# Gated delta rule of a decoder trunk: half-width updates in the block inverse, and the next round's norms and decay made between its levels

## The edit

- The four rounds are written out instead of looped, and each engine's list is ordered anew. `cst`, `vS`, and the mask of `DT` with `strict` are gone; factors are read from `gt` directly.
- **Spreads by group.** The factor matmuls go in groups of 4 blocks (one chunk), each into one of the banks 1, 3, 5 in turn, followed by one DVE instruction over 128x512 (four of 128x128 for the decay, `CUM`). Round 0 makes its eight groups ahead. The groups of round r+1 are made inside round r: at most one behind each level's X (`behind_x`: this round's `QG` twice, then `KN`, `KB` of the next) and one behind each D (`behind_d`: `CUM`, `QN` of the next). The exponential of the decay (ACT, 128x512) goes with them.
- **Levels on halves.** X, E's update and D's update are made for the half of the columns that changes: matmuls with 128 weight columns and 64 moving columns, all 8 blocks in one bank (X in bank 0, E in bank 2, D in bank 4), ACT copies 128x512 into the strided half of `X_` and clears the other half (`clear`, one more ACT instruction of 128x512 per level), DVE subtracts 128x512 each. E's update comes before D's and has its own semaphore step, so the next X waits for E only, and the next E's update for D. The first `E_` and `D_` are a copy of `ident` from POOL (`refill`) with two DVE instructions of 128x512 each.
- POOL no longer makes B(1) (DVE does, in two instructions of 128x512) but makes `vb` (before: DVE L1229).
- `pe_fox_values`: two calls in the opening, then one in each level. `pe_fox_turn` moves between the solve and the recurrence.
- **Recurrence.** State times `qg` is issued ahead of the wait for `vn`; the state's update and the output are separate groups with semaphore steps of their own.
- Semaphores of the samples' softmax stages are merged (`by_dve`, `by_pe`); the instructions stay.

The diff, cut to PE's list, ACT's and DVE's level loop, and POOL's list:

```diff
+            for group in spread_of(0):
+                spread(group)
+            for r in range(ROUNDS):
+                pe.wait_ge(gd["pre"], 8 if r == 0 else all_spread(r - 1))
+                if r:
+                    pe.wait_ge(gd["uc"], 2 * r)
+                each(lambda x: mm(P01[:, x, :], kn[:, x, :], kb[:, x, :], start=True, stop=True), "p")
+                if r:
+                    pe.wait_ge(gd["oc"], 2 * r)
+                each(lambda x: nc.tensor.transpose(P45[:, x, :], kn[:, x, :], ident[:]), "p")
+                if r:
+                    pe.wait_ge(gd["s"], 1 + 2 * r)
                 each(lambda x: mm(P23[:, x, :], kn[:, x, :], qn[:, x, :], start=True, stop=True), "p")
+                pe.wait_ge(gd["lt"], 2 * r + 1)
+                each(lambda x: nc.tensor.transpose(P01[:, x, :], LT[:, x, :], ident[:]), "p")
+                pe.wait_ge(gd["ac"], 3 * r + 1)
+                each(lambda x: nc.tensor.transpose(P45[:, x, :], big[:, 8 + x % HA, tokens(r, x // HA)], ident[:]), "p")
...
+                for q in range(2):
+                    pe_fox_values(pe, r, 0, q)
                 for s in range(1, 7):
+                    pe.wait_ge(gd["ed"], 13 * r + 2 * s - 1)
...
+                    each(lambda x: mm(bank_half1(0, x, s), B_[s % 2][:, x, :], half1(E_, x, s, 1), start=True, stop=True), "x")
...
+                    spread(behind_x(r)[s - 1])
+                    pe.wait_ge(gd["xc"], 6 * r + s)
+                    pe.wait_ge(gd["ed"], 13 * r + 2 * s)
+                    each(lambda x: mm(bank_half1(2, x, s), D_[:, x, :], half1(X_, x, s, 1), start=True, stop=True), "e")
                     if s < 6:
+                        each(lambda x: mm(bank_half1(4, x, s), X_[:, x, :], half1(D_, x, s, 0), start=True, stop=True), "e")
+                    pe_fox_values(pe, r, *V_BEHIND[s - 1])
+                    spread(behind_d(r)[s - 1])
...
                 each(lambda x: mm(P23[:, x, :], kbg[:, x, :], E_[:, x, :], start=True, stop=True), "u")
-                pe.wait_ge(gd["uc"], i * 2 + 2)
+                each(lambda x: mm(P01[:, x, :], E_[:, x, :], vb[:, x, :], start=True, stop=True), "u")
+                pe_fox_turn(pe, r)
+                pe.wait_ge(gd["uc"], 2 * r + 1)
                 for a in range(2):
...
                     for x in hs:
+                        mm(bank4(5)[:, x % 4, :], S_[:, x % 4, :], qg[:, x, :], start=(x == hs[0]), stop=False)
+                    pe.wait_ge(gd["vn"], 2 * r + a + 1)
+                    each(lambda x: mm(bank4(2)[:, x % 4, :], kd[:, x, :], vn[:, x, :], start=True, stop=True), "su", hs)
+                    each(lambda x: mm(bank4(5)[:, x % 4, :], vn[:, x, :], AT[:, x, :], start=False, stop=(x == hs[-1])), "o", hs)
```

```diff
                 for s in range(1, 7):
+                    act.wait_ge(gd["x"], 6 * r + s)
+                    copy(half(X_, s, 1), bank_half(0, s)).then_inc(gd["xc"], 1)
+                    if s < 6:
+                        act.wait_ge(gd["e"], 11 * r + 2 * s)
+                        clear(s + 1)
+                    decays(behind_d(r)[s - 1])
...
                 for s in range(1, 7):
+                    take(behind_x(r)[s - 1])
+                    dve.wait_ge(gd["e"], 11 * r + 2 * s - 1)
+                    dve.wait_ge(gd["ed"], 13 * r + 2 * s)
+                    vv.tensor_tensor(half(E_, s, 1), half(E_, s, 1), bank_half(2, s), ALU.subtract).then_inc(gd["ed"], 1)
                     if s < 6:
+                        dve.wait_ge(gd["e"], 11 * r + 2 * s)
+                        vv.tensor_tensor(half(D_, s, 0), half(D_, s, 0), bank_half(4, s), ALU.subtract).then_inc(gd["ed"], 1)
+                    take(behind_d(r)[s - 1])
```

```diff
+            refill()
+            for r in range(ROUNDS):
+                pool_fox_values(pool, r)
+                pool.wait_ge(gd["ac"], 3 * r + 1)
+                if r:
+                    pool.wait_ge(gd["su"], 2 * r)
+                g.tensor_tensor(split(kbg), split(ktok), per_token(G_BE, r), ALU.mult).then_inc(gd["kb"], 1)
+                g.tensor_tensor(split(kd), split(ktok), per_token(G_KD, r), ALU.mult).then_inc(gd["kb"], 1)
+                for s in range(2, 7):
+                    if s == 2:
+                        pool.wait_ge(gd["ac"], 3 * r + 2)
+                        pool.wait_ge(gd["ed"], 13 * r + 1)
+                    else:
+                        pool.wait_ge(gd["x"], 6 * r + s - 2)
+                    g.tensor_tensor(B_[s % 2], L_, over8(lev[:, s, :]), ALU.mult).then_inc(gd["b"], 1)
+                    if s == 3:
+                        pool.wait_ge(gd["ac"], 3 * r + 3)
+                        g.tensor_tensor(split(vb), split(vtok), per_token(G_B, r), ALU.mult).then_inc(gd["kb"], 1)
```

More of the change, by code:

```diff
@@ L1073, in build @@
         Q8 = 2 * HA * P
+        ROUNDS = QT // 2
         def quad(buf, n):
             return part(buf, n * Q8, 2 * HA, P)
-        kn, kb, qn, qg, vS, ktok, vb, kbg = (quad(hTf, n) for n in range(8))
-        kd, DT, AT, LT, L_, E_, D_ = (quad(wk, n) for n in range(7))
-        X_, B_, u_, wT, vn = DT, (LT, kn), kb, L_, D_
-        S_ = part(wk, 7168, HA, P)
-        cst = part(wk, 7680, 2, 11, 4)
-        P01, P23, P45, P67 = (psf[:, 1024 * n:1024 * n + 1024].rearrange("p (x n) -> p x n", n=P) for n in range(4))
@@ L1085, in cc @@
-        def cc(kind, x):
-            return cst[:, x // HA, kind, x % HA:x % HA + 1]
-        def per_token(kind):
-            return cst[:, :, kind, :].rearrange("p a (h n) -> p a h n", n=1).to_broadcast([P, 2, HA, P])
+        w_quads = part(w.rearrange("p a b c -> p (a b c)"), 0, 2 * Q8)
+        kn, kb, qn, qg, vn, ktok, vb, kbg = (quad(hTf, n) for n in range(8))
+        kd, X_, AT, LT, L_, E_, D_ = (quad(wk, n) for n in range(7))
+        DT, B_odd = (quad(w_quads, n) for n in range(2))
@@ new lines, in behind_d, with all_spread @@
+        def behind_d(r):
+            nxt = [(kind, r + 1, a) for kind in (CUM, QN) for a in range(2)] if r + 1 < ROUNDS else []
+            return (nxt + [None] * 6)[:6]
+        GROUPS = spread_of(0)
+        for _r in range(ROUNDS):
+            for _a, _d in zip(behind_x(_r), behind_d(_r)):
+                GROUPS += [g for g in (_a, _d) if g]
+        N_GROUP = {g: n for n, g in enumerate(GROUPS)}
+        def all_spread(r):
+            return 1 + max(N_GROUP[g] for g in spread_of(0) + [g for q in range(r + 1) for g in behind_x(q) + behind_d(q) if g])
@@ new lines, in spread @@
+            def spread(group):
+                if group is None:
+                    return
+                kind, r, a = group
+                n = N_GROUP[group]
+                to = bank4(1 + 2 * (n % 3))
+                if n >= 3:
+                    pe.wait_ge(gd["pre"], n - 2)
+                for h in range(HA):
+                    ins = mm(to[:, h, :], cc(KIND[kind], r, 4 * a + h).to_broadcast([P, P]),
+                             (upper if kind == CUM else ident)[:, :], start=True, stop=True)
+                ins.then_inc(gd["bc"], 1)
@@ new lines, in act_gdn, with clear, decays @@
+            copy = lambda out, src: nc.scalar.activation(out, src, ACT.Copy)
+            def clear(s):
+                shape = [P, 2 * HA * 64 >> s, 1 << s]
+                nc.scalar.activation(half(X_, s, 0), ones[:, 0:1].rearrange("p (y r) -> p y r", r=1).to_broadcast(shape),
+                                     ACT.Copy, scale=0.0)
+            def decays(group):
+                if group is not None and group[0] == CUM:
+                    a = group[2]
+                    act.wait_ge(gd["pre"], N_GROUP[group] + 1)
+                    nc.scalar.activation(DT[:, 4 * a:4 * a + 4, :], DT[:, 4 * a:4 * a + 4, :], ACT.Exp).then_inc(gd["ex"], 1)
@@ L1204, in dve_gdn, with take @@
             link = S["dve"].link
+            def take(group):
+                if group is None:
+                    return
+                kind, r, a = group
+                n = N_GROUP[group]
+                bank = bank4(1 + 2 * (n % 3))
+                dve.wait_ge(gd["bc"], n + 1)
+                if kind == CUM:
+                    for h in range(HA):
+                        ins = vv.scalar_tensor_tensor(out=DT[:, 4 * a + h, :], in0=bank[:, h, :], scalar=cc(G_GC, r, 4 * a + h),
+                                                      in1=neg_ji[:], op0=ALU.subtract, op1=ALU.add)
+                else:
+                    to, lo = {KN: (kn, 4), QN: (qn, 0), KB: (kb, 4), QG: (qg, 0)}[kind]
+                    ins = vv.tensor_tensor(to[:, 4 * a:4 * a + 4, :], big[:, lo:lo + 4, tokens(r, a)], bank, ALU.mult)
+                ins.then_inc(gd["pre"], 1)
```

301 lines of the change are left out of this document (148 added, 153 removed).

## The program it belongs to

```python
lmat  = where(strict, einsum('id,jd->ij', kb, kc) * decay, 0)      # kb = k * beta, decay = exp(gc_i - gc_j), causal
t_inv = inverse(eye + lmat)                                        # unit lower triangular
u = t_inv @ (v * beta);  w = t_inv @ (kb * exp(gc))
a_qk = where(causal, (q @ k.T) * decay, 0)
def step(s, ...):                                                  # chunk after chunk
    v_new = u_i - w_i @ s
    o_i   = (q_i * exp(g_i)) @ s + a_i @ v_new
    s     = s * exp(g_last) + (k_i * exp(g_last - g_i)).T @ v_new
```

## The kernel as it stood

| | us |
|---|---|
| median of 3 runs | 4378.6 (4378.32 to 4379.95) |
| the profiled execution, its own time | 4383.36 |
| its span | 4381.8 |
| PE busy | 3797.5 (87%) |
| DVE busy | 1671.5 (38%) |
| POOL busy | 1296.2 (30%) |
| ACT busy | 701.2 (16%) |
| mean granted TensorE clock | 0.923 of full |

### Profiler output for the unedited kernel

How to read it: one execution, slowest core, us unless ns; L and a number is a source line. 1 busy time by engine, 2 the same in 40 slices (tenths; PEclk the granted TensorE clock), 3 DMA queues, 4 the chain that set the end, 5 groups by cost and what they waited for, 6 DMA issues and landing times.

```text
span 4381.8 us, 56464 instructions
## 1 busy us (share of the span) xinstructions
PE 3797.5 (87%) x22341; PEld 3455.7 (79%) x22341; DVE 1671.5 (38%) x1617; ACT 701.2 (16%) x1030; POOL 1296.2 (30%) x723
## 2 busy tenths in 40 slices
PE   6988899677768798889999998992878789999997
PEld 5766666566668697789999998942878689999997
DVE  1035488533324205242312234998311524122232
ACT  1024311111101103020101112122111212010010
POOL 1000122211104041334444444600313134444442
PEclk9899999688878898899999999995999899999998
DMA  1000145522221232311111111100141411111111
GB/s 70 29 20 0 59 150 162 104 76 77 77 110 44 67 115 91 130 39 45 47 48 44 48 48 44 48 0 2 39 149 61 165 39 39 45 47 48 45 47 58
DMA packets 77633, 282.26 MB, mean 64 GB/s; under 512 B 9113, under 2 KB 9386, under 8 KB 74066
## 3 DMA queue, kind: packets, MB, share of 16 engines
q1 hardware_dynamic: 53282, 170.22, 12.8%
q0 software_dynamic: 24240, 110.42, 7.5%
HBM read 256.88 MB, written 24.77 MB: 64 GB/s over the span
## 4 chain that ended last, share of the span: by engine, by line
PE 67%; issue 12%; DVE 12%; ACT 3%; DMA 2%; POOL 2%; SPq 1%; DVEq 1%; POOLq 0%; ACTq 0%
PE ps L464 45%; PE ps L448 3%; PE ps L509 1%; DVE wk L939 1%; PE ps L1482 1%; DVE la L427 1%; DMA w_raw<-wallb 1%; PE ps L1147 1%; PE ps L644 1%; DVE la L1854 1%; DVE h_lo L421 1%; PE ps L663 1%; PE ps L1134 1%; PE ps L1510 1%; DVE wk L941 1%
## 5 line engine op out<-in xcount | busy, mean ns | idle before, releaser
L292 POOL TENSOR_TENSOR w_hi<-w_raw,ones 128x1024 fp32r<-128x1024 f32 x192 | 466.2, 2428 | 1265.0 <-PE ps L464 1215.3
L464 PE MATMUL ps<-h_hi,w_hi 128*128 128x344 f32 x3072 | 662.8, 325 | 61.6 <-DVE h_lo L421 33.1
L464 PE MATMUL ps<-h_lo,w_hi 128*128 128x344 f32 x3072 | 658.0, 323 | 0.0
L464 PE MATMUL ps<-h_hi,w_lo 128*128 128x344 f32 x3072 | 654.5, 322 | 0.0
L464 PEld LDWEIGHTS ps<-h_hi,w_hi 128*128 128x128 f32 x3072 | 523.3, 191 | 67.8 <-issue 49.8
L293 POOL TENSOR_TENSOR w_lo<-w_raw,w_hi 128x1024 fp32r<-128x1024 f32 x192 | 558.7, 2910 | 15.1
L464 PEld LDWEIGHTS ps<-h_lo,w_hi 128*128 128x128 f32 x3072 | 526.0, 191 | 0.0
L464 PEld LDWEIGHTS ps<-h_hi,w_lo 128*128 128x128 f32 x3072 | 517.6, 190 | 0.0
L448 PE MATMUL ps<-hT,w 128*128 128x344 f32 x1152 | 340.9, 459 | 4.7 <-ACT wk L999 2.1
L464 PE MATMUL ps<-a_lo,w_hi 128*128 128x344 f32 x1536 | 325.9, 320 | 0.0
L464 PE MATMUL ps<-a_hi,w_hi 128*128 128x344 f32 x1536 | 325.8, 320 | 0.0
(11 more groups left out here) (419 smaller groups left out, 4320.8 us busy)
## 6 DMA issues: line engine op xcount, KB each, us to landing
w_raw<-wallb SPq DMA_DIRECT2D x224, 512.0 KB, 3.5
xT<-kpool POOLq DMA_DIRECT2D x128, 256.0 KB, 3.2
xT<-vpool SPq DMA_DIRECT2D x128, 256.0 KB, 2.9
xT<-cmk POOLq DMA_DIRECT2D x16, 1024.0 KB, 5.3
w<-wall SPq DMA_DIRECT2D x14, 1024.0 KB, 5.0
x_spill<-xT POOLq DMA_DIRECT2D x2, 4128.0 KB, 19.4
xT<-x_spill POOLq DMA_DIRECT2D x2, 4128.0 KB, 14.2
xT<-cmv POOLq DMA_DIRECT2D x8, 1024.0 KB, 5.4
```

Of the source, the lines that this page charges most:

```text
L292: S["pool"].link(nc.gpsimd.tensor_tensor(w_hi[:, s], w_raw[:, s], one, ALU.mult))
L464: ins = nc.tensor.matmul(ps[:, 3 * (j % 2) + n, 0:N3], wt[:, j % 2, k, :], src[:, k, n * N3:(n + 1) * N3], start=(k == 0 and n_pass == 0), ...
```

## Forecast, written ahead of the run

No engine fills a round of 109.25 us; hand-overs bound it. Start 827.4, four rounds 271.3 and clock loss 10 end the rule at 1108.7, 146.7 less: 4383.4 becomes 4236.7, the median 4.8 lower, 4232; range 4205 to 4305.

## Measured

New time over old: 0.968, so faster.

The changed kernel takes **4236.6 us** (median of 4 runs, 4234.8 to 4242.0) against 4378.5 for the kernel before on the same chip (4 runs, 4368.1 to 4380.0): a ratio of **0.968**, interval 0.9665 to 0.9701. The profiled execution took 4234.8 with a span of 4233.1. 4232 was forecast, with a range of 4205 to 4305.

The account below looks back on a forecast made before the run.

Parts of the forecast that it names:

- Ahead of the rounds: Before round 0: PE starts about 816.6; eight factor groups and the cold start take 10.8, so round 0 begins at 827.4.
- Opening, 8.4 + 0.25: Start of each round: PE's matmuls and two values calls take 8.4, DVE's work hidden; 0.25 added for a page wait.
- Half-width matmuls save nothing on PE: X, E and D groups in the levels: 64 moving columns cost PE the same as 128, 1.78 per 16 records.
- Rival 3: Levels: narrow matmuls are faster after all, 0.056 a record, six levels 31.7, total 4172; chance 0.04.
- Levels, 8.26 each and 46.8 for six: Rounds 0 to 2: 8.26 with two spreads, 7.37 for level 5, 5.6 for level 6, 0.8 for the decay's exponential.
- Solve and recurrence, 13.5: End of each round: solve, turn and two recurrence chunks take 13.5, against 22.0 before.
- A round, 68.9: Each of rounds 0 to 2: 8.4 + 0.25 + 46.8 + 13.5 = 68.9 against 109.25 before.
- The last round, 64.6 + 10: Last round: 64.6 with nothing to prepare, plus 10, half of some 20 possible loss at half clock.
- The rule's end: Last PE record of the delta rule: 827.4 + 271.3 + 10 = 1108.7 instead of 1255.4.
- What follows, unchanged: Everything after the rule starts from the same event and takes as long as before; merged semaphores cost nothing.
- Rival 1: Levels of all rounds: clock flickers, half the level time at 1.2 GHz, 19 a round, total 4298; chance 0.12.
- rival 2: Whole rule: half clock for good, levels 84.8, slower than before at 4398; chance 0.06.
- Rival 4: Page ring: work does not overlap as written, pages a level late, 5 a level, 4332; 0.12 including other new waits.

Follow-up runs that it names:

- e8: e6 with nothing halved: ACT copies and DVE subtracts 128x1024, no clearing copies; 4250.6 us, ratio 0.9706.
- e6: Changed kernel with all ten spreads in each round's own opening and X, E and D computed over all 128 columns; 4237.8 us, ratio 0.968.
- e7: Changed kernel with the edits of e2 and e3 together; 4214.8 us.
- e3: Changed kernel with POOL's kbg and kd moved behind B(2), and B(2) behind the first D; 4231.9 us, ratio 0.9673.
- e0: The changed kernel run again, unedited; 4236.5 us, ratio 0.9686.
- e2: Changed kernel plus four unread full-width matmuls behind X in the last round's levels 3 to 6; 4215.2 us, ratio 0.9626.
- e5: Changed kernel with all ten spreads in each round's own opening, X, E and D still over 64 columns; 4368.2 us, ratio 0.9979.
- e1: Changed kernel with 32 moving columns for 64 in X, E and D, inverse left uncomputed; 4313.8 us, one run.
- e4: Changed kernel with D's update ahead of E's again; 4238.0 us, ratio 0.9686.
- e9: The kernel of e7 once more with more runs; 4212.0 us.

## Afterwards

### Why the prediction was right, point by point

By the profiled execution, 4234.8 against 4236.7 forecast for it; by the medians, 4236.6 against 4232. The mechanism held: the gain is waiting removed, and e8 has 127 of the 142 without any half width. Two terms were off by some 10 each, in opposite directions. The steps, in their order:

- **Ahead of the rounds.** PE starts when `cst` and `vS` are gone: the gates are made at 813.7, 10.8 of cold start and eight groups were forecast, 9.9 measured (round 0 begins at 823.6). Right. The start itself is 2.9 earlier than my 816.6. That is no effect of the change: over the traces of the changed kernel and its variants the gates are ready anywhere from 811.8 (e6) to 818.3 (e7), with the same instructions ahead of them; the 816.5 of before lies within.
- **Opening, 8.4 + 0.25.** Measured 8.2, 8.1, 8.9 and 8.9 from the first matmul to X. The size held, one step failed: "AT, two halves of B(1) and D's start ... hidden, with 0.9 to spare", for which I took 0.69 each. L1346 and L1357 stretch to 2.43 and 2.74 beside POOL, the spare is gone and 0.71 + 0.59 stand on PE. e3 shows that it is POOL's presence. What tells these two from most others is where their operands lie: L1346 and L1357 read two tiles in SBUF, while a DVE instruction with one operand in PSUM keeps its 0.69 beside POOL (L1329 at 982.57 in the kernel after, POOL from 981.66 on). The Trainium skill states this ("SBUF — State Buffer", section Who interferes with whom): a DVE instruction with two SBUF inputs contends with a GpSimd instruction that reads SBUF, one with at most one does not. The trace agrees, and it was there to be read before predicting.
- **Half-width matmuls save nothing on PE.** Right: 1.73 from E to D at 64 columns and 1.71 at 32 (behind a spread), 1.84 at 64 and 1.89 at 128 (behind a wait). Rival 3 (groups of 0.9) is out. The price of 1.78 for 128 columns was a misreading: it runs from the first matmul record of D (1093.64) to the first weight load of E (1095.42), while E's first matmul record starts at 1.89, as in e6:

```profile
1095.53 1.95 PE L1156 MATMUL ps<-wk 128*128 128x128 f32 x16
```

  Over a level the small errors cancel (values 1.00 for 1.07, D to values 1.88 for 1.78). The table of the Trainium skill that the prediction held against itself ("TensorE: Matmul & The Clock Gate", section Back-to-back issue gap) is for the gap of a matmul by itself: the same section says that in a stream of weight loads and matmuls both set the spacing. Read so, it does not speak for rival 3. The traces fit that: 0.11 a record at 32, 64 and 128 columns, each with its own weight load.
- **Levels, 8.26 each and 46.8 for six.** 8.29, and 47.6, 47.0, 47.0. The 0.8 for the decay's exponential did not appear: DVE needs 1.13 where I bounded it by 1.5, and ACT is done when X's last result comes. In its place the first level of a round is longer, 9.2 to 9.8 for 8.29; 0.6 of it is the wait for the stretched DVE instruction, and with POOL moved (e3) it is 8.5 and 8.6 in rounds 2 and 1.
- **Solve and recurrence, 13.5.** From 948.09 to 961.59 in the kernel after: 13.5. Strided halves at 0: 0.60 on ACT and 0.69 on DVE, right.
- **A round, 68.9.** 69.3, 68.7, 69.4.
- **The last round, 64.6 + 10.** Wrong by 11: it took 85.7. The mechanism was right (levels of 64-column matmuls without the spreads can lose the clock); the mis-sized term is "I take half of it, 10". The loss was near the whole that I had worked out, some 20 (5.2 in each of the four levels without a spread): 62.2 - 43.4 = 18.8 in this execution, 11.0 in that of e0, 21 by the medians against e2. A level at 0.50 takes 13.25, where I had 12.6 at most. In e0's trace the loss was about the half that I took; by the medians it is the whole. The Trainium skill would have taken none (the same page, section Why this matters for your kernels: no long idle gaps). Here that rule is not enough: in the levels of e5 that lose the clock PE never pauses for more than 1.52 at a time.
- **The rule's end.** 1108.7 forecast, 1116.6 measured: -3 from the start, -1 from the cold start, +1 from three rounds, +11 from the last.
- **What follows, unchanged.** Wrong by 10 in the lucky direction, which is why the total is right within 2. From the rule's end to the end of the span it was 4381.8 - 1255.4 = 3126.4 before and is 4233.1 - 1116.6 = 3116.5 now. Lining up the same DVE instructions of both traces, the distance grows from 139.7 at the rule's end to 146.4 at the end of the first cross attention, and by some 2 in the second layer. The instructions are the same there (the semaphores of the cross attention's softmax are merged as well, but most of the growth lies ahead of them). What differs is the clock. These are the 30 us from 430 us behind the rule's end, before and after:

```profile
1685.40:1715.40 30.00, 27.74 (x176) 25.58 (x175) 22.72 (x16) 10.81 (x25) 5.28 (x6) 0.89 0.24 79
1546.60:1576.60 30.00, 26.46 (x201) 25.07 (x200) 21.55 (x18) 13.65 (x35) 5.29 (x6) 1.00 0.31 105
```

  An earlier start doesn't explain it: e5's rule ends at 1251.2, only 4 us ahead of the kernel before, and what follows takes 3113.6 there with a clock of 1.00 in the same stretch; the other variants take 3111 to 3118. Against them stands a single trace of the kernel before, of an execution 4.9 above the median of its runs. By the medians the whole gain is 141.9, and the rule's by the traces 138.8, so only about 3 of the 10 are left. The rest may be that one slow execution; why its clock was lower there stays open. Without this luck and with the rest as it was, the forecast for the profiled execution would have been 8 too low.

Rival 1 came nearest to true at 32 columns (e1: 4313.8, levels of 67 to 72; 4298 and 66 were priced for 64), rival 2 when the spreads were taken away (e5: 4368.2, 0.2% below the kernel before and 132 above the changed one, levels of 74; 4398 and 85 were priced, with spreads). Both sums were of the right size, for kernels one edit away. Both took 1.45 for a call of the values at half clock, a row in which the clock changes; it is 1.87. Rival 4 did not happen: the longest wait of PE for a page in the rule is 0.47 in the kernel after, 1.12 in any trace here. One result can't tell whether the chances of 0.12 and 0.06 were fair.

### What to carry over

Count PE's records, not its columns: with 128 weight columns, an fp32 matmul of 32 or 64 moving columns cost PE what one of 128 cost, to 0.1 us in a level of 7.5. Halving the columns paid on the engines that read the result (13 us), and it freed the banks that the spreads use. Where narrow matmuls ran in a row the clock could fall: at full width, or with the next round's full-width spreads mixed in (rounds 0 to 2), no trace with 64 or 128 columns lost it. With one spread a level or none it fell in the last round of five traces (after, e0, e3, e4, e9) and in every round of e5. So mix independent full-width matmuls between narrow ones, or leave them wide. Filler under a wait was worth more than it cost (21 us). When a DVE instruction with two SBUF operands is moved under POOL's work, its duration from a quiet row doesn't hold.

### What the runs showed that I had not expected

- PE's pauses alone don't tell what the clock does: with the same pauses it stayed at 1.00 at 128 columns (e6) and fell at 64 (e5), it stayed at 1.00 with a wait of 1.11 in every level (e8), and once at 0.50 it stayed there with PE busy for 64.83 of 64.90 us (e9).
- Once lost under 64-column matmuls the clock stayed away for 72 to 75 us (e5) and 65 us (e9), and came back only 1.5 to 3.5 us into the solve (e5) or 2 us ahead of it (e9). That is no rule: in e0 it came and went inside the last levels.
- A DVE instruction of 0.69 takes up to 2.74 beside POOL, and POOL's own grows from 2.35 to 2.88.
- The changed program differs by 15 us between four executions (4227.7 to 4243.1), and the executions of e9 fall into two groups 30 apart (4210 to 4213, and 4242 and 4245). The kernel before isn't steady either: 10 in the seven runs beside e0, 13 in the eleven beside e5.
